# One layer on 8 cores: the mixing and cross-attention stage reordered into one pipeline over 128-token tiles, and half of the down weights gathered in f32

## What was changed

`stage_d` becomes one pipeline over single tiles. The mixing product of tile i+2 is cut into four column groups that are put between the parts of tile i's cross attention, and the f32 transposition and router product of tile i-1 go into the same step. Three one-bank PSUM tensors are handed round by one order of uses (`order`, `bank`, `m_begin`); h has 5 buffers, into which x is loaded directly, and the merged input 3. The second norm no longer scales h in place: the transposition takes h as it is, the row factor is applied to the logits, and ScalarE writes the scaled bf16 copy in place of the copy that GpSimd made. Roots become exp(-0.5 ln). Routing takes 4 tiles at a time instead of 2, in four parts spread over steps. The merged activations lie in DRAM by tile (4 KB to a partition) instead of by channel block, and are stored two blocks at a time.

Of each expert's down weights only the first half (`w_dnA`) is cast ahead, so there are 160 casting DMAs, 24 of them in `stage_d`, up to 4 to a tile. The second half (`w_dnB`) is gathered from the f32 input by a DMA that casts on the way into SBUF. One memory tile is loaded later, in `stage_m`.

```diff
-NPRE = NE
+HDN = 2 * D
+N_CASTS = 5 * NE
...
-        I['w_dn'] = self.din('w_dn', [NE * 128, FC * D])
+        I['w_dnA'] = self.din('w_dnA', [NE * 128, HDN])
+        I['w_dnB'] = self.din('w_dnB', [NE * 128, HDN])
...
-        self.wdnB = self.dscratch("wdnB", [NE * 128, FC * D], BF16)
+        self.wdnB = self.dscratch("wdnB", [NE * 128, HDN], BF16)
...
-        self.mergedS = self.dscratch("mergedS", [128, KC, T], BF16)
+        self.mergedS = self.dscratch("mergedS", [NT, 128, KC * 128], BF16)
...
-        if val > 0 and self.n_precast < 6 * NPRE:
+        if val > 0 and self.n_precast < N_CASTS:
...
-            if self.n_precast >= 6 * NPRE:
+            if self.n_precast >= N_CASTS:
...
-            ex, m = divmod(self.n_precast, 6)
+            ex, m = divmod(self.n_precast, 5)
...
-                r0, dst, src = ex * 128 + 64 * (m - 4), self.wdnB, I['w_dn']
-                pool.dma_start(out=dst[r0:r0 + 64, :].rearrange("a (b c) -> (a b) c", c=2048),
-                               in_=src[r0:r0 + 64, :].rearrange("a (b c) -> (a b) c", c=2048)).then_inc(self.s_wB[ex // 8], 16)
+                r0, dst, src = ex * 128, self.wdnB, I['w_dnA']
+                pool.dma_start(out=dst[r0:r0 + 128, :].rearrange("a (b c) -> (a b) c", c=2048),
+                               in_=src[r0:r0 + 128, :].rearrange("a (b c) -> (a b) c", c=2048)).then_inc(self.s_wB[ex // 8], 16)
...
-                    if j >= 2 and n == 0:
-                        pool.wait_ge(mg_stored[j % 2], 16 * (j // 2))
-                    pool.tensor_tensor(out=mg[j % 2][:, n * 512:(n + 1) * 512], in0=s0[n % 2][:], in1=s1[n % 2][:], op=ALU.add).then_inc(merged, 1)
+                    jp = j // 2
+                    if jp >= 2 and j % 2 == 0 and n == 0:
+                        pool.wait_ge(mg_stored[jp % 2], 16 * (jp // 2))
+                    pool.tensor_tensor(out=mg[jp % 2][:, 4 * n:4 * n + 4, j % 2, :], in0=s0[n % 2][:].rearrange("p (a t) -> p a t", a=4),
+                                       in1=s1[n % 2][:].rearrange("p (a t) -> p a t", a=4), op=ALU.add).then_inc(merged, 1)
...
+            sp.dma_start(out=self.mt[:], in_=I['mem'][0:128, :]).then_inc(self.s_mem_loaded[0], 16)
+            for jp in range(KC // 2):
+                sp.wait_ge(merged, 8 * (jp + 1))
+                sp.dma_start(out=self.mergedS.rearrange("a p (k t) -> p a k t", t=128)[:, :, 2 * jp:2 * jp + 2, :],
+                             in_=mg[jp % 2][:]).then_inc(mg_stored[jp % 2], 16)
+            for b in range(2):
+                sp.wait_ge(mg_stored[b], 16 * KC // 4)
...
-        mgt = self.sbs(les, "mgt", 2, [128, KC, 128], BF16)
-        xt = self.sbs(les, "xtD", 2, [128, D], F32)
-        h = self.sbs(les, "hD", 2, [128, D], F32)
-        xs = self.sbs(les, "xsD", 2, [128, D], BF16)
-        hn1T = self.sbs(les, "hn1T", 2, [128, KC, 128], BF16)
-        hn2T = self.sbs(les, "hn2T", 2, [128, KC, 128], F32)
+        mgt = self.sbs(les, "mgt", NG3, [128, KC, 128], BF16)
+        h = self.sbs(les, "hD", NH, [128, D], F32)
+        xs = self.sb(les, "xsD", [128, D], BF16)
+        hb = self.sbs(les, "hbD", 2, [128, D], BF16)
+        hn1T = self.sb(les, "hn1T", [128, KC, 128], BF16)
+        hn2T = self.sb(les, "hn2T", [128, KC, 128], F32)
...
-        PA = self.pss(les, "PA", 2, [128, D])
...
+        M = self.pss(les, "PM", 3, [128, 512])
+        TB = self.pss(les, "PT", 2, [128, 1024], BF16)
+        Q = self.ps(les, "PQ", [128, 512])
+        S = self.ps(les, "PS", [128, XH * MEM])
...
+        order = [('mix', t, cg) for cg in range(4) for t in range(LEAD)]
+        for i in range(NT + 1):
+            a = i + LEAD
+            order += [('mix', a, 0), ('mix', a, 1)] if a < NT else []
+            order += [('tr', i - 1, c) for c in range(4)] if i > 0 else []
+            order += [('mix', a, 2)] if a < NT else []
+            order += [('lg', i - 1, 0)] if i > 0 else []
+            order += [('o', i, 0)] + [('xo', i, c) for c in range(4)] if i < NT else []
+            order += [('mix', a, 3)] if a < NT else []
+            order += [('cnt', i // R - 1, 0)] if i % R == R - 1 and i > R else []
+        order += [('cnt', NB4 - 1, 0)]
+        place = {k: n for n, k in enumerate(order)}
...
+        def m_begin(*key):
+
+            if place[key] >= 3:
+                pe.wait_ge(m_free, place[key] - 2)
+            return bank(*key)
...
-            for pi in range(NT // 2):
-                self.precast(8 if pi < NT // 2 - 1 else 6 * NPRE, pe_mix, 2 * pi + 1)
-                for li in range(2):
-                    tt = 2 * pi + li
-                    pool.wait_ge(a_xo, 3 * tt + 3)
-                    pool.tensor_copy(out=xs[li][:], in_=h[li][:]).then_inc(hb_done, 1)
-                if pi > 0:
-                    pool_scatter(pi - 1)
-            pool_scatter(NT // 2 - 1)
-
-        def pool_scatter(pi):
-            pool.wait_ge(v_rt, N_RT * (pi + 1))
-            for tt in (2 * pi, 2 * pi + 1):
+            for i in range(NT):
+                self.precast(4 if i < NT - 1 else N_CASTS, m_full, done('o', i, 0))
+                if i >= R + R - 1 and i % R == R - 1:
+                    pool_scatter(i // R - 1)
+            pool_scatter(NB4 - 1)
...
-        def sp_load(tt):
-            li = tt % 2
-            ts_ = slice(tt * 128, (tt + 1) * 128)
-            if tt >= 2:
-                sp.wait_ge(pe_mix, tt - 1)
-            sp.dma_start(out=mgt[li][:], in_=self.mergedS[:, :, ts_]).then_inc(mgt_loaded[li], 16)
-            if tt >= 2:
-                sp.wait_ge(v_h, tt - 1)
-            sp.dma_start(out=xt[li][:], in_=I['x'][ts_, :]).then_inc(xt_loaded[li], 16)
+        def sp_mgt(t):
+            if t >= NG3:
+                sp.wait_ge(m_full, done('mix', t - NG3, 3))
+            sp.dma_start(out=mgt[t % NG3][:].rearrange("p k t -> p (k t)"), in_=self.mergedS[t]).then_inc(mgt_loaded[t % NG3], 16)
+
+        def sp_x(t):
+            if t >= NH:
+                u = t - NH
+                sp.wait_ge(m_full, done('tr', u, 3))
+                sp.wait_ge(a_n2, 4 * u + 4)
+                sp.wait_ge(h2_stored[u % NH], 16 * (u // NH + 1))
+            sp.dma_start(out=h[t % NH][:], in_=I['x'][t * 128:(t + 1) * 128, :]).then_inc(x_loaded[t % NH], 16)
+
+        def sp_hn(t):
+            sp.wait_ge(a_n2, 4 * t + 4)
...
-            sp_load(0)
-            sp_load(1)
+            for t in range(3):
+                sp_mgt(t)
+                sp_x(t)
...
-            for tt in range(NT):
-                if tt % 2 == 0 and tt + 2 < NT:
-                    sp_load(tt + 2)
-                    sp_load(tt + 3)
-                sp.wait_ge(v_xo, 2 * tt + 1)
-                sp.dma_start(out=self.h2S[tt * 128:(tt + 1) * 128, :], in_=h[tt % 2][:]).then_inc(h2_stored[tt % 2], 16)
-                if tt % 2 == 1:
-                    sp_hn(tt - 1)
-                    sp_hn(tt)
+            for i in range(NT + 1):
+                if i + 3 < NT:
+                    sp_mgt(i + 3)
+                    sp_x(i + 3)
+                if i > 0:
+                    sp_hn(i - 1)
+                if i < NT:
+                    sp.wait_ge(m_free, done('xo', i, 3))
+                    sp.dma_start(out=self.h2S[i * 128:(i + 1) * 128, :], in_=h[i % NH][:]).then_inc(h2_stored[i % NH], 16)
+            for b in range(NH):
+                sp.wait_ge(h2_stored[b], 16 * len(range(b, NT, NH)))
...
+        def pe_mix(t, cg, lo=0, hi=KC):
+            if lo == 0:
+                if cg == 0:
+                    pe.wait_ge(mgt_loaded[t % NG3], 16 * (t // NG3 + 1))
+                if t == 0:
                     pe.wait_ge(wmix_loaded[cg], 16)
-                for kc in range(KC):
-                    m = pe.matmul(PA[li][:, cg * 512:(cg + 1) * 512], mgt[li][:, kc, :], wmix[cg][:, kc, :],
-                                  start=(kc == 0), stop=(kc == KC - 1))
-            m.then_inc(pe_mix, 1)
-
...
+            for cg in range(4):
+                for t in range(LEAD):
+                    pe_mix(t, cg)
+            pe_tr1_prog(0)
+            for i in range(NT + 1):
+                a = i + LEAD
+                if i < NT:
+                    pe_q_prog(i)
+                if a < NT:
+                    pe_mix(a, 0)
+                    pe_mix(a, 1, 0, 8)
+                if i < NT:
+                    pe_qt_prog(i)
+                if a < NT:
+                    pe_mix(a, 1, 8, KC)
+                if i < NT:
+                    pe_s_prog(i)
+                if i > 0:
+                    pe_tr2_prog(i - 1)
+                if a < NT:
+                    pe_mix(a, 2)
+                if i < NT:
+                    pe_pt_prog(i)
+                if i > 0:
+                    pe_rt_prog(i - 1)
+                if i < NT:
+                    pe_o_prog(i)
+                if i + 1 < NT:
+                    pe_tr1_prog(i + 1)
+                if i < NT:
+                    pe_xo_prog(i)
+                if a < NT:
+                    pe_mix(a, 3)
```

(224 more changed lines are left out.)

348 lines of the change are left out of this document (150 added, 198 removed).

## What the kernel has to compute

```python
def reference(x, mem, ...):
    xn = rms_norm(h, norm_mix_g)                       # h = x at first
    ca, cb, q, k, v, gl = split(xn @ w_in)
    y_conv = conformer_conv(ca, cb, ...)               # depthwise, width 31
    y_attn = sliding_window_gqa(q, k, v, ...) @ w_attn_out
    g = sigmoid(gl)
    merged = g[..., 0, :] * y_conv + g[..., 1, :] * y_attn
    h = h + merged @ w_mix_out                         # 2048 x 2048
    h = h + memory_cross_attention(rms_norm(h, norm_x_g), rms_norm(mem, norm_mem_g), ...)
    h = h + hierarchical_moe(rms_norm(h, norm_moe_g), ...)

def memory_cross_attention(xn, memn, w_xq, w_xkv, qg, kg, w_xo):   # 4 heads of 128, 256 memory rows
    q = rms_norm(xn @ w_xq, qg); k, v = split(memn @ w_xkv); k = rms_norm(k, kg)
    return softmax(q @ k.T * 128 ** -0.5) @ v @ w_xo

def hierarchical_moe(xn, ...):     # 32 experts in 4 groups, the best group, then its 2 best experts
    # tokens sorted by expert; for each expert:
    g, u = split(xb @ w_gu[e])     # 2048 -> 2 x 512
    return (silu(g) * u) @ w_dn[e] # 512 -> 2048
```

## Baseline

| | |
|---|---|
| time, 3 runs (median) | 4141.39 us (4141.26 to 4151.1) |
| profiled execution, slowest core | 4250.8 us (cores 4143.6 to 4250.8) |
| PE, DVE, ACT, POOL busy over the span | 70%, 26%, 21%, 14% |
| DMA queue 0 (GpSimd's DMAs) | 499.25 MB, 67.7% of 16 engines |
| DMA queue 1 (SyncE's DMAs) | 59120 packets, 145.56 MB, 10.3% |
| all packets, those under 512 B | 114232, 56663 |
| chain that ended last: SyncE's queue at line 1073 | 12% |
| chain that ended last: gather of the gate/up weights | 10% |

### Profiler output for the unedited kernel

How to read it: one execution, slowest core, us unless ns; L and a number is a source line. 1 busy time by engine, 2 the same in 40 slices (tenths; PEclk the granted TensorE clock), 3 DMA queues, 4 the chain that set the end, 5 groups by cost and what they waited for, 6 DMA issues and landing times.

```text
span 4250.8 us, 42739 instructions; the slowest of 8 cores (4143.6 to 4250.8 us)
## 1 busy us (share of the span) xinstructions
PE 2982.3 (70%) x14855; PEld 1463.5 (34%) x14855; DVE 1125.8 (26%) x1478; ACT 875.7 (21%) x1687; POOL 578.1 (14%) x654
## 2 busy tenths in 40 slices
PE   4999996885578999992565336543628898888820
PEld 3343442432234444441233224331413444444410
DVE  6110104235531111111232223222322233232234
ACT  5000004455530111111221122112201121111100
POOL 0000000012221121210001000110021222221221
PEclk9788888986679999995777667666758999999965
DMA  8778780659999999997866696668638878978878
GB/s 213 89 89 96 88 94 0 95 85 109 109 118 139 120 134 120 133 125 131 131 120 98 107 128 78 109 107 123 73 105 280 279 248 288 322 278 287 293 272 281
DMA packets 114232, 647.56 MB, mean 152 GB/s; under 512 B 56663, under 2 KB 56791, under 8 KB 88032
## 3 DMA queue, kind: packets, MB, share of 16 engines
q0 software_dynamic: 54912, 499.25, 67.7%
q1 hardware_dynamic: 59120, 145.56, 10.3%
HBM read 1024.29 MB, written 284.97 MB: 308 GB/s over the span
## 4 chain that ended last, share of the span: by engine, by line
PE 53%; DMA 19%; SPq 12%; ACT 6%; DVE 4%; issue 3%; another core or an unknown queue 2%; DVEq 0%; POOL 0%; ACTq 0%; POOLq 0%
SPq L1073 12%; DMA s_wgu<-wguB,s_widx 10%; PE p_psC L473 6%; PE p_PA L1108 6%; PE p_psG L912 5%; PE p_psG L907 5%; PE p_psGt L1634 4%; PE p_psUp L1634 4%; PE p_psA L459 3%; PE p_psB L464 3%; DMA y<-s_htH 3%; PE p_psQ L649 3%; ACT s_P L802 3%; PE p_psYa L920 2%; PE p_psYc L917 2%
## 5 line engine op out<-in xcount | busy, mean ns | idle before, releaser
L1634 PE MATMUL p_psGt<-s_wgu,s_XeT 128*128 x1008 | 265.1, 423 | 115.1 <-DMA s_wgu<-wguB,s_widx 109.4
L1108 PE MATMUL p_PA<-s_wmix,s_mgt 128*128 128x512 bf16 x1024 | 240.9, 401 | 96.3 <-DMA s_mgt<-mergedS 81.7
L1167 PE MATMUL p_PA<-s_cst,s_hD 128*128 128x128 f32 x256 | 51.3, 384 | 339.4 <-ACT s_hD L1232 339.4
L473 PE MATMUL p_psC<-s_u,s_diag 128*128 128x512 bf16 x992 | 258.9, 432 | 14.8 <-DVE s_u L503 14.8
L912 PE MATMUL p_psG<-s_xnT,s_wr 128*128 128x512 bf16 x1024 | 233.4, 381 | 14.2 <-DMA s_wr<-w_ring 14.2
L907 PE MATMUL p_psG<-s_xnT,s_wr 128*128 128x512 bf16 x1024 | 233.1, 381 | 1.6 <-DVEq L90 1.6
L1649 PE MATMUL p_psY<-s_wdn,s_actT 128*128 x1008 | 227.8, 379 | 3.7 <-DMA s_wdn<-wdnB,s_widx 2.5
L1634 PE MATMUL p_psUp<-s_wgu,s_XeT 128*128 x1008 | 227.8, 379 | 0.0
L1634 PEld LDWEIGHTS p_psGt<-s_wgu,s_XeT 128*128 128x128 bf16 x1008 | 106.3, 107 | 249.9 <-issue 168.0
L1717 DVE TENSOR_TENSOR s_hact<-p_psUp,s_sg 128x512 bf16<-128x512 f32 x63 | 43.5, 691 | 560.7 <-PE p_psUp L1634 560.7
L938 DVE TENSOR_TENSOR s_s<-p_psYc,s_s 128x512 f32<-128x512 f32 x64 | 44.2, 691 | 527.6 <-PE p_psYc L917 527.6
(11 more groups left out here) (291 smaller groups left out, 4169.2 us busy)
## 6 DMA issues: line engine op xcount, KB each, us to landing
wguB<-w_gu POOLq DMA_DIRECT2D x128, 1024.0 KB, 28.7
wdnB<-w_dn POOLq DMA_DIRECT2D x64, 1024.0 KB, 24.1
s_wr<-w_ring POOLq DMA_DIRECT2D x82, 512.0 KB, 9.1
ysS<-s_ye SPq DMA_DIRECT2D x63, 512.0 KB
s_xtA<-x SPq DMA_DIRECT2D x16, 1024.0 KB, 8.3
s_xtD<-x SPq DMA_DIRECT2D x16, 1024.0 KB, 85.2
h2S<-s_hD SPq DMA_DIRECT2D x16, 1024.0 KB, 10.7
s_htH<-h2S SPq DMA_DIRECT2D x16, 1024.0 KB, 7.9
```

The source lines that it names most:

```text
L473: m = pe.matmul(psC[nb][:], diag[:, k, :], u[:, c, n * 512 + k:n * 512 + k + 512], start=(k == 0), stop=(k == CW - 1))
L1108: m = pe.matmul(PA[li][:, cg * 512:(cg + 1) * 512], mgt[li][:, kc, :], wmix[cg][:, kc, :], start=(kc == 0), stop=(kc == KC - 1))
L1634: m = pe.matmul(ps[:], XeT[i % 2][:, kc, :], wgu8[:, bass.ds(off + 2 * (kc * 2 * DE + o), 2 * DE)].bitcast(BF16), start=(kc == 0), stop=(k ...
```

## Measured

Change in run time: -7.4%.

The kernel took 3842.68 us (median; 3827 to 3853) against 4141 to 4151 us before: 0.9264 times, 95% interval 0.9224 to 0.9304, or 305 us less. The same kernel measured again later gave 0.9255 (0.9226 to 0.9283).

What follows compares the result with a forecast made beforehand. The prediction saw no engine limiting the mixing stage, only waits between tile pairs, and the expert stage near its PE and DMA limits. 4141 - 440 (mixing) + 65 (experts) gave about 3770 us, range 3690 to 3890.

Steps and rivals of the forecast that it cites:

- the two mechanisms: Mixing stage: TensorE's waits between small steps go, gain about 440 us; expert stage: f32 gathers cost about 65 us.
- the casts fit beside the stage: Mixing stage: 32 fewer casts leave some 450 us of DMA work in place of 766, which fits.
- the load ahead of it stays: Before the mixing stage: the load of the weights, 82 us, was to remain unchanged.
- the hold of SyncE's queue: Mixing stage, each pair: next loads hold the queue some 79 us, delaying h's store, ACT and PE; the change breaks this.
- the mixing stage "650 us": Mixing stage after the change: PE's 578 us of work, some handover stalls, two mixing products ahead and a routing tail.
- A cast of 1 MB costs about 10 us of DMA time: Casts ahead of and in the mixing stage: 36.15 MB in 352 us, about 10 us for each.
- 95 us more DMA time, loss about 65 us: Expert stage: casting 1 MB for each of 32 experts adds 95 us to 729, part of it in idle DMA time.
- The opposite outcome named in the prediction: Mixing stage stays near 1050 us through small steps and casts, f32 gathers cost 150 us, kernel about 4250 us; slower 0.03.

## Review

### Why the prediction was right, and which sizes were off

The prediction was 3770 us, in a range of 3690 to 3890 us; the kernel took 3843 us. The direction and the two mechanisms (idle time of TensorE taken out of the mixing stage, a price in the expert stage) were right; the gain was 305 us where 371 were forecast, because the size of the mixing stage after the change was put too low. Three steps on the way were wrong: that the casts fit beside the stage, that the load ahead of it stays, and that the hold of SyncE's queue is the wait whose end brings the gain.

**Main cause: the mixing stage no longer leaves TensorE idle between the small steps of a pair of tiles.** Its stretch went from 1094 to 730 us on the slowest core of each profile, from 1084 to 691 us in the median of the cores. With the casts of the stage out of the way, the old order needed 51 us a tile (102 us a pair, TensorE busy 73 us of it), the new one 31.6 us, with TensorE 93% busy and its granted clock at 0.99 instead of 0.77. Of the 19.6 us saved for a tile, 12.5 are idle time (14.6 to 2.1) and 7.0 are busy time (36.5 to 29.5) of the same number of matmuls at the higher clock. With all casts in place, an old pair took 126 to 147 us. The change bundles the order on TensorE, more buffers, direct loads of x and fewer handovers; what each of them is worth was not measured. The Trainium skill, "TensorE: Matmul & The Clock Gate", section "What's actually happening", says that the array runs at 1.2 GHz when it has been idle and at 2.4 GHz when busy; the granted clocks agree with it: 0.50, the lower level, in a stretch in which TensorE was busy 3 of 64 us, and 0.99, next to the upper, in the six tiles with it 93% busy.

**The pipeline is the larger part, fewer casts the smaller, and neither makes the result alone.** The new layout of the merged input alone gave 0.991 times the time before, with the stage still at 1087 us. The pipeline on top of it, with all casts and the bf16 gather, gave 0.953 and 873 us on the same chip. The f32 gather of half of the down weights alone (32 fewer casts) gave 0.981 and 928 us. All together gave 0.926 and 691 us. The reason that casts still matter is measured: 62 casts at 9.4 us are 583 us of DMA time, and with them the pipelined stage had the DMA engines 93% busy. 30 casts are 282 us.

**The step that was mis-sized: the mixing stage "650 us".** The prediction compared DMA work of the whole stage (450 us) with its length and found that it fits. As a sum it does (the DMA engines were 67% busy over 730 us, 489 us), but not in time: the 30 casts are issued 4 to a tile in the first 8 tiles, 38 us of DMA work where a tile could take 31.6 us, besides the tile's own 3 MB. So the first 485 us of the stage had the DMA engines 90% busy, the loads of the merged input took 57 us instead of 7, and TensorE waited 112 us for them in 4 waits on the slowest core. 730 us less those 112 is 618, just under the estimate. With the 30 casts put behind the stage, it took 581 us instead of 691 and 705 (median of the cores, two measurements of the changed kernel); that kernel was slower, 3999 us, as the casts then delayed the experts. The Trainium skill, "DMA: Bandwidth & Descriptors", section "Issuing engines are not separate DMA queues", says that DMAs of SyncE, ScalarE and GpSimd run on the same 16 engines and interleave; the 57 against 7 us agree: SyncE's loads pay for GpSimd's casts.

**"A cast of 1 MB costs about 10 us of DMA time":** right; 9.4 us when it runs alone.

**The price in the expert stage, "95 us more DMA time, loss about 65 us":** right. With the second half gathered from bf16 instead, queue 0 took 644 us of DMA time in that stage instead of 742, 98 less, and the stage 875 us instead of 925, 50 less; the whole kernel of that run was about 75 us shorter by its ratio. About half of the added DMA time fell into idle DMA time. The forecast took 5.8 us per MB for the casting load from the load of the mixing weights; its 72.8 us are 89.1% of 81.74 us, where the window of that share is 82.63 us long (73.6 us), which changes nothing.

**"The load of the weights ahead of the mixing stage, 82 us, stays":** wrong, in the change's favour. TensorE's first product came 34 us earlier (50 us after the stage before, not 84) as soon as the merged activations lay in DRAM by tile. What it had waited for was its input, which came in 256-byte packets and landed after 83 us, not the weights.

**"SyncE's queue is held for some 79 us by the loads of the next pair", and the change breaks this:** the hold ended, but its end is not what made the gain. The new layout alone ended it, and the stage stayed at 1087 us: the store of h took 44 us in its place. Behind both stood the casts. 8 casts at 9.4 us are 75 us for a pair, and pairs without casts, still with the 256-byte packets, showed neither the hold nor the slow store (4 us).

**The sum:** on the slowest cores of the two profiles, -364 (mixing) -32 (ahead of it) +69 (experts) is -327 us; the timed kernels differ by 305. By the medians of the cores, -373 (from the first mixing to the first expert product) -32 +47 is -358 us. These 22 and 53 us are not explained. The profile of before came from a longer execution than the timed ones (4144 to 4251 us, by core), and which stage took the excess is not known. The two profiles themselves differ by 425 us, of which 83 lie ahead of these stages, on a core that came late, and 15 between and behind them.

The opposite outcome named in the prediction, a stage bound by small steps near 1050 us, did not occur: without casts TensorE was idle for 7% of a tile.

### What to carry to other kernels

Put the rate of background DMA beside the time of the step that it is issued in, not its total beside the stage's: 4 casts of 9.4 us to a tile that could take 31.6 us starve a stage whose total DMA work fits easily. When a queue is held by a load, ask what fills the DMA engines before the order or the packets of that queue are changed; removing the hold alone moved the wait to the next DMA. And a cast may be moved to a stage with idle DMA time even if its cost per byte stays: taking 32 casts out shortened the mixing stage by 156 us in the old order and by 175 us in the pipeline, and their replacement lengthened the expert stage, whose DMA engines were 83% busy before, by 50 to 60 us.

### What the runs showed that was not expected

- The two parts together give slightly more than their product: 0.981 x 0.953 is 0.935 (0.928 to 0.941 by the ends of their intervals), measured 0.926 (0.922 to 0.930).
- Casting from DRAM to DRAM takes 9.0 us per MB written with nothing else running (24.41 MB in 220 us, at a DMA share of 1.0), against 5.8 us per MB for the casting load of the mixing weights into SBUF (12.6 MB) and 3.0 us for the gathers of the expert stage before (120.5 MB in 357 us, nearly all bf16 weights).
- Packets of 256 bytes in the merged input cost 34 us once, at the head of the stage, and nothing measurable in it, although they held SyncE's queue for 61 to 83 us in the seven pairs with 8 casts.
- With the casts last, TensorE and DVE waited 305 to 310 us for the end of the stage, of which the last 58 us show hardly any DMA traffic. What they wait for is open.
